# Six raw weight slots in the expert stages, and a first modulation shared by VectorE and TensorE

## The chip, the cores and the metric
The kernel runs on one core of a Trainium2 chip. The metric is device time in microseconds (us) of one execution. TensorE (PE) does the matmuls, VectorE (DVE) and ScalarE (ACT) the elementwise work; GpSimd (POOL) issues small and indexed transfers, SyncE (SP) the bulk ones.

## What is computed
A two-layer trunk over 512 tokens of width 1024, all in float32, with one conditioning vector c:

```python
c_act = silu(c)
for layer in range(2):
    sh1, sc1, g1, sh2, sc2, g2 = split(c_act @ ada_w[layer] + ada_b[layer], 6)
    h = rmsnorm(x, norm_mix[layer]) * (1 + sc1) + sh1
    y = retention(h) if layer == 0 else diff_attention(h, k_shared, v_shared)
    x = x + g1 * y
    h = rmsnorm(x, norm_ffn[layer]) * (1 + sc2) + sh2
    # 16 experts, top 1 of 4 groups, then top 2 of its 4; rows sorted by expert in blocks of 128
    for block, e in blocks:                       # 18 blocks in layer 0, 17 in layer 1 here
        hid = silu(h[block] @ w1[e]) * (h[block] @ w3[e])
        out[block] = hid @ w2[e]
    x = x + g2 * combine(out)
```

Between the layers a shared K/V projection is made from x, with its own norm and modulation.

## The kernel before
**Weights.** Every weight matrix comes as chunks of 128 partitions x 2048 floats (1 MiB). A chunk lands in a raw slot of `RAW` (`RING` = 4 slots), ScalarE rounds it to its high part in `WH` (`split_hi`, L258), VectorE subtracts to get the low part in `WL` (`split_lo`, L265), and TensorE makes three matmuls of each pair of tiles (`mm3`, L270 to L272). `WH` and `WL` have four slots too. `raw_used` counts low parts done and starts at 4; SP issues the load of chunk k when it reaches k+1, so when the low part of chunk k-4 is done. `split_hi` waits for the arrival and, by `pe_steps`, for TensorE to have finished chunk k-4.

**An expert block.** It has 12 chunks: gate, up and down of four each. SP loads gate and up of block b, then down of block b-1 (`expert_load`). TensorE does gate(b), transposes the hidden rows of b-1 in the middle, up(b), the transposes of the next block's tokens (L553), and down(b-1). VectorE multiplies the hidden layer at L708. POOL copies an index (L505), gathers the next block's rows (L508) and scatters the results (L638). There are 16 blocks and as many more as experts have over 128 rows.

**The start of an expert stage.** The norm writes the high parts of the token rows into `AH` (act_hi), 4 x 1024 floats a partition, the low parts into `AL`. After routing, 16 matmuls pick the first block's rows out of them (`pick_tokens`, L547). SP has loaded chunks 0 to 3 during the stage before, and chunks 4 and 5 as soon as the low parts of 0 and 1 are done. Then it waits for the 8 small scatters of slot numbers (L964) and loads the index table (L500); chunk 6 is behind that in its queue. In `AH` nothing is read after the pick until the next norm.

**The first modulation.** It needs shift and scale of the first norm: 2048 columns, four quarters of 512, each with two chunks of `ada_w`. VectorE multiplies each chunk's four parts with the activated c and accumulates (`ada_acc`, L381 and L383); TensorE sums over the partitions with ones (L390) into one row; VectorE adds the bias row (L397); POOL stores the row to memory (L1213) and, after four, broadcasts shift and scale to all partitions (L302, L303). The first norm begins with L324. Twenty-four more quarters are made the same way during the four heads of the retention.

## Time and profile before
| | |
|---|---|
| median of the runs | 2372.66 us (2372.15 to 2382.66) |
| profiled execution, its own time | 2369.24 us |
| its span, first to last instruction | 2367.6 us |
| busy: TensorE, VectorE, ScalarE | 87%, 73%, 54% |
| first modulation and norm | 0 to 73 us |
| four heads | 73 to 536 us |
| expert stage of layer 0 | about 595 to 1260 us |
| combine, K/V, attention | 1262 to 1665 us |
| expert stage of layer 1 | about 1715 to 2334 us |

Busy shares are averages over stages that have different limits; the stage windows are what counts. A busy TensorE may still run at its lower clock.

### The profile page before, as it was taken

The numbers are of one execution on the slowest core, as the hardware profiler recorded it, in microseconds if no ns is written. First come the engines' busy times: TensorE is split into PE (matmuls) and PEld (weight loads), VectorE is DVE, ScalarE is ACT, GpSimd is POOL, SyncE is SP. The second block draws the span as 40 slices with busy tenths as digits, with TensorE's granted clock in tenths as the row PEclk, the third lists the DMA queues.
The fourth block names the chain that finished last, engine by engine and source line by source line (L and its number), as shares of the span: only waits on it lengthen the run. The fifth ranks groups of instructions, "written<-read, shape, count | busy, mean of one in ns | idle before, by whom it ended". The sixth has DMA issues, their size and how long they took to land.

```text
span 2367.6 us, 30437 instructions
## 1 busy us (share of the span) xinstructions
PE 2059.2 (87%) x9424; PEld 1644.8 (69%) x9424; DVE 1736.0 (73%) x1589; ACT 1274.4 (54%) x1200; POOL 296.6 (13%) x297
## 2 busy tenths in 40 slices
PE   1899999996799999999993987777589999999992
PEld 0768686865688878777773775555578887887882
DVE  5858686867588888888886434545668888988984
ACT  1231313233577777777773425444367777777872
POOL 2000000002211111111210000000212112101100
PEclk9999999996899999999996987787689999999996
DMA  8545565644799999999994220102389999999993
GB/s 296 179 169 182 182 205 176 206 157 144 251 363 380 364 355 382 354 355 356 353 363 177 70 82 18 63 18 73 133 296 375 369 372 360 377 371 358 377 367 135
DMA packets 201869, 601.46 MB, mean 254 GB/s; under 512 B 24347, under 2 KB 32667, under 8 KB 201824
## 3 DMA queue, kind: packets, MB, share of 16 engines
q1 hardware_dynamic: 182128, 560.00, 64.8%
q0 software_dynamic: 19696, 40.92, 5.0%
q8 instruction: 22, 0.36, 0.1%
q14 instruction: 23, 0.19, 0.0%
HBM read 592.03 MB, written 28.93 MB: 262 GB/s over the span
## 4 chain that ended last, share of the span: by engine, by line
PE 44%; DMA 22%; DVE 18%; issue 7%; ACT 6%; POOL 1%; DVEq 0%; SPq 0%; ACTq 0%; POOLq 0%
DMA w_raw<-in_moe_w 20%; PE acc L270 10%; PE acc L272 10%; PE acc L271 10%; DVE w_lo L265 7%; ACT w_hi L258 4%; DVE scratch L383 3%; PE aux L270 2%; PE aux L272 2%; PE aux L271 2%; PE aux L1492 2%; ACT w_raw L1390 1%; PE acc L832 1%; DVE small L1753 1%; PE aux L345 1%
## 5 line engine op out<-in xcount | busy, mean ns | idle before, releaser
L265 DVE TENSOR_TENSOR w_lo<-w_raw,w_hi 128x2048 fp32r<-128x2048 f32 x468 | 1066.0, 2289 | 254.9 <-ACT w_hi L258 241.8
L258 ACT ACTIVATE w_hi<-w_raw 128x2048 fp32r<-128x2048 f32 x468 | 895.5, 1917 | 497.5 <-DMA w_raw<-in_moe_w 269.1
L270 PE MATMUL acc<-w_hi,act_hi 128*128 128x512 f32 (+1 forms) x2016 | 780.2, 387 | 45.5 <-DVE w_lo L265 25.4
L272 PE MATMUL acc<-w_hi,act_lo 128*128 128x512 f32 (+1 forms) x2016 | 765.2, 380 | 0.0
L271 PE MATMUL acc<-w_lo,act_hi 128*128 128x512 f32 (+1 forms) x2016 | 765.2, 380 | 0.0
L270 PEld LDWEIGHTS acc<-w_hi,act_hi 128*128 128x128 f32 x2016 | 384.9, 191 | 149.0 <-DVE w_lo L265 42.3
L272 PEld LDWEIGHTS acc<-w_hi,act_lo 128*128 128x128 f32 x2016 | 384.0, 190 | 72.0
L271 PEld LDWEIGHTS acc<-w_lo,act_hi 128*128 128x128 f32 x2016 | 384.9, 191 | 65.9
L270 PE MATMUL aux<-w_hi,act_hi 128*128 128x512 f32 x560 | 224.1, 400 | 12.9 <-DVE act_lo L686 10.4
L271 PE MATMUL aux<-w_lo,act_hi 128*128 128x512 f32 x560 | 219.6, 392 | 0.0
L272 PE MATMUL aux<-w_hi,act_lo 128*128 128x512 f32 x560 | 219.4, 392 | 0.0
L638 POOL DMA_INDIRECT y_tok<-scratch x35 | 51.3, 1467 | 933.3 <-ACT scratch L630 907.4
L383 DVE SCALAR_TENSOR_TENSOR scratch<-w_raw,small,scratch 128x512 f32<-128x512 f32 x196 | 147.4, 752 | 10.5 <-DVE scratch L383 3.2
L270 PEld LDWEIGHTS aux<-w_hi,act_hi 128*128 128x128 f32 x560 | 105.9, 189 | 39.6 <-issue 10.9
L272 PEld LDWEIGHTS aux<-w_hi,act_lo 128*128 128x128 f32 x560 | 105.9, 189 | 22.6
L271 PEld LDWEIGHTS aux<-w_lo,act_hi 128*128 128x128 f32 x560 | 106.1, 190 | 20.8
L345 PE MATMUL aux<-table,scratch 128*128 128x128 f32 x160 | 36.3, 404 | 73.2 <-DVE scratch L332 73.2
L345 PEld LDWEIGHTS aux<-table,scratch 128*128 128x128 f32 x160 | 30.2, 215 | 80.0 <-DVE scratch L332 79.7
L508 POOL DMA_INDIRECT scratch<-x_hat,scratch x35 | 75.0, 2142 | 45.8 <-POOL scratch L505 25.4
L1571 PEld LDWEIGHTS aux<-scratch,w_raw 128*128 128x128 f32 x160 | 30.8, 278 | 47.7 <-ACT w_raw L1396 42.3
L1571 PE MATMUL aux<-scratch,w_raw 128*128 x160 | 38.5, 396 | 28.8 <-ACT w_raw L1396 28.7
L390 PE MATMUL aux<-scratch,ones 128*1 128x512 f32 x56 | 31.9, 654 | 32.0 <-DVEq L385 16.0
(229 smaller groups left out, 1612.3 us busy)
## 6 DMA issues: line engine op xcount, KB each, us to landing
w_raw<-in_moe_w SPq DMA_DIRECT2D x420, 1024.0 KB, 7.0
w_raw<-in_ada_w SPq DMA_DIRECT2D x48, 1024.0 KB, 5.2
w_raw<-in_ret_w_in SPq DMA_DIRECT2D x24, 1024.0 KB, 5.2
w_raw<-in_kv_ada_w SPq DMA_DIRECT2D x8, 1024.0 KB, 5.2
w_raw<-in_ret_w_out SPq DMA_DIRECT2D x8, 1024.0 KB, 5.0
x_hat<-scratch POOLq DMA_DIRECT2D x16, 512.0 KB, 6.7
w_raw<-in_kv_w SPq DMA_DIRECT2D x8, 1024.0 KB, 6.6
scratch<-y_tok SPq DMA_DIRECT2D x6, 1024.0 KB, 7.2
```

What stands on the lines that cost most here:

```text
L258: eng.activation(WH[:, wslot, :], RAW[:, rslot, :], ACT.Copy).then_inc(hi_done, 1)
L265: eng.tensor_tensor(WL[:, wslot, :], RAW[:, rslot, :], WH[:, wslot, :].bitcast(F32), ALU.subtract).then_inc(raw_used, 1)
L270: nc.tensor.matmul(out_ap, ah, wh, start=first, stop=False)
L271: nc.tensor.matmul(out_ap, ah, wl, start=False, stop=False)
L272: return nc.tensor.matmul(out_ap, al, wh, start=False, stop=last)
L345: last = nc.tensor.transpose(AUX[:, q, (k % 4) * P:(k % 4 + 1) * P], hr[:, k * P:(k + 1) * P], ident)
L383: o.step(dve.scalar_tensor_tensor(ACC1[buf], w, s, ACC1[buf], ALU.mult, ALU.add))
L390: nc.tensor.matmul(AUX[0:1, 3, :], ONES[:, 0:1], ACC1[buf], start=True, stop=True).then_inc(ada_ps, 1)
L508: pool.indirect_dma_start(out=XR, out_offset=None, in_=x_hat[layer], in_offset=bass.IndirectOffsetOnAxis(ap=GATHER_IDX, axis=0), bounds_ch ...
L638: pool.indirect_dma_start(out=y_tok[layer], out_offset=bass.IndirectOffsetOnAxis(ap=SCATTER_IDX, axis=0), in_=YS, in_offset=None, bounds_c ...
L1492: last = nc.tensor.matmul(AUX[:, PV_BANK[t], :], ST[:, at_:at_ + P], V1[:, m, :], start=(m == 0), stop=(m == t))
L1571: last = nc.tensor.matmul(AUX[:, 2 + p, 0:P], EE[u % 3][:, 1, k * P:(k + 1) * P], v, start=(k == 0), stop=(k == qb))
```

## The change
The expert stages get six raw slots (`MOE_RING`): the two new ones, `RAW_AH`, lie over `AH`. The load of chunk k waits for the low part of chunk k-6, and chunks 4 and 5 of a stage, the first that use the new slots, wait for the pick (`picked`) instead. The split slots stay four. The first two K/V chunks go to slots that are free earlier. In the first modulation, VectorE accumulates the even chunks, TensorE multiplies the odd ones in fp32 with c broadcast over 128 columns, and adds VectorE's sum with broadcast ones, so that all partitions hold the row; the bias comes as one broadcast of 1 MB, and the add writes shift and scale in place. `pre_dve` and `pre_pe` free the raw slots of these eight chunks; `raw_used` gets their eight at the end. The later modulation stores wait for their landing behind the store rather than ahead of the next bias load; the counts of `row_out` are four lower. The diff below is cut to its core, most context lines included.

```diff
@@ -47,6 +47,7 @@
 RING = 4
+MOE_RING = 6
@@ -94,7 +95,9 @@
+ah_at = (nc.sbuf_base + 31) // 32 * 32
 AH = sb("act_hi", [P, KD, T], F32R)
+RAW_AH = nc.alloc_sbuf_tensor_at("w_raw_more", [P, MOE_RING - RING, 2048], F32, offset=ah_at)
@@ -134,7 +137,7 @@
 GATE = sc(8448, 1024)
-ROWS0 = SC[0:1, 8448:8448 + 4 * 512]
+BIAS0 = sc(8448, 2048)
...
@@ -159,6 +162,7 @@
 cact_done, ada_ready, ada_ps = sem("cact_done"), sem("ada_ready"), sem("ada_ps")
+pre_dve, pre_pe = sem("pre_dve"), sem("pre_pe")
@@ -241,28 +245,34 @@
 def moe_arrived(layer, n0, slot):
-    at = C_MOE0 // RING
-    return at if layer == 0 else n0 * (MOE_CHUNKS // RING) + (at + [7, 5, 4, 0][slot])
+    at = C_MOE0 // RING if slot < RING else 0
+    if layer == 0:
+        return at
+    return n0 * (MOE_CHUNKS // MOE_RING) + (at + [7, 5, 4, 0, 0, 0][slot])
+def raw_slot(s):
+    return RAW[:, s, :] if s < RING else RAW_AH[:, s - RING, :]
 def load_chunk(eng, slot, src, kt, used):
         eng.sem_inc(sp_held, 1)
-    eng.dma_start(RAW[:, slot, :].rearrange("p (k n) -> p k n", k=kt), src).then_inc(raw_arrived[slot], 16)
+    eng.dma_start(raw_slot(slot).rearrange("p (k n) -> p k n", k=kt), src).then_inc(raw_arrived[slot], 16)
 def split_hi(eng, rslot, wslot, arrived, steps):
         eng.wait_ge(pe_steps, steps)
-    eng.activation(WH[:, wslot, :], RAW[:, rslot, :], ACT.Copy).then_inc(hi_done, 1)
+    eng.activation(WH[:, wslot, :], raw_slot(rslot), ACT.Copy).then_inc(hi_done, 1)
 def split_lo(eng, rslot, wslot, arrived, steps, hi):
     eng.wait_ge(hi_done, hi)
-    eng.tensor_tensor(WL[:, wslot, :], RAW[:, rslot, :], WH[:, wslot, :].bitcast(F32),
+    eng.tensor_tensor(WL[:, wslot, :], raw_slot(rslot), WH[:, wslot, :].bitcast(F32),
 def mm3(out_ap, ah, al, wh, wl, first, last):
@@ -298,7 +308,7 @@
     if n == 0:
-        hold(pool, row_out, 64)
+        return
@@ -320,7 +330,7 @@
 def norm_dve_rows(dve, n, t, o):
     if t == 0:
-        dve.wait_ge(mod_in, 48 * (n + 1))
+        dve.wait_ge(mod_in, 48 * n + 16)
...
@@ -390,17 +399,51 @@
 def ada_row(dve, q):
-    first = isinstance(q, int)
-    bias = ROWS0[:, q * 512:(q + 1) * 512] if first else ROW
     dve.wait_ge(ada_ps, q + 1)
-    dve.wait_ge(bias_in, 64 if first else (q + 1) * 16)
-    dve.tensor_tensor(bias, AUX[0:1, 3, :], bias, ALU.add).then_inc(row_ready, 1)
+    dve.wait_ge(bias_in, (q + 1) * 16)
+    dve.tensor_tensor(ROW, AUX[0:1, 3, :], ROW, ALU.add).then_inc(row_ready, 1)
+def first_ada_dve(dve, o, q):
+    slot = 2 * q % RING
+    dve.wait_ge(raw_arrived[slot], 16 * (2 * q // RING + 1))
+    if q >= 2:
+        dve.wait_ge(ada_ps, q - 1)
+    for k in range(4):
+        w, s = RAW[:, slot, k * 512:(k + 1) * 512], cT[:, k:k + 1]
+        if k == 0:
+            o.step(dve.tensor_scalar(ACC1[q % 2], w, s, None, ALU.mult))
+        else:
+            o.step(dve.scalar_tensor_tensor(ACC1[q % 2], w, s, ACC1[q % 2], ALU.mult, ALU.add))
+    dve.sem_inc(pre_dve, 1)
+    dve.sem_inc(ada_ready, 1)
+def first_ada_pe(pe, q):
+    slot = (2 * q + 1) % RING
+    pe.wait_ge(raw_arrived[slot], 16 * ((2 * q + 1) // RING + 1))
+    for k in range(4):
+        last = nc.tensor.matmul(AUX[:, q, :], cT[:, 4 + k:5 + k].to_broadcast([P, P]), RAW[:, slot, k * 512:(k + 1) * 512],
+                                start=(k == 0), stop=False)
+    last.then_inc(pre_pe, 1)
+    pe.wait_ge(ada_ready, q + 1)
+    nc.tensor.matmul(AUX[:, q, :], ONES[:, 0:1].to_broadcast([P, P]), ACC1[q % 2], start=False, stop=True).then_inc(ada_ps, 1)
+def first_ada_row(dve, o, q):
+    v = norm_views(0)
+    half = v["B" if q < 2 else "S"][:, (q % 2) * 512:(q % 2 + 1) * 512]
+    dve.wait_ge(ada_ps, q + 1)
+    if q == 0:
+        dve.wait_ge(bias_in, 64)
+    o.step(dve.tensor_tensor(half, AUX[:, q, :], BIAS0[:, q * 512:(q + 1) * 512], ALU.add))
+    dve.sem_inc(row_ready, 1)
 def ada_store(pool, q, bias, flat):
-    hold(pool, row_out, q * 16)
     pool.dma_start(ada_rows[flat, :], ROW).then_inc(row_out, 16)
+    hold(pool, row_out, q * 16 + (-48))
 def head_half(h, j):
@@ -489,10 +532,10 @@
-def expert_chunk(sp, layer, what, q, expert, used):
+def expert_chunk(sp, layer, what, q, expert, slot, used):
     src = io[W_OF[what]][layer:layer + 1, ds(expert, 1), q * 256:(q + 1) * 256, :]
-    load_chunk(sp, q, src.rearrange("o e (k p) n -> p (o e k) n", p=P), 2, used)
+    load_chunk(sp, slot, src.rearrange("o e (k p) n -> p (o e k) n", p=P), 2, used)
 def index_load(sp, layer):
@@ -513,14 +556,16 @@
 def first_load(sp, layer, c0, base):
     for i in range(8):
-        used = c0 + (i + 1)
+        used = c0 + (i + 1) if i < RING else c0 + (i - 1) if i >= MOE_RING else None
+        if i == RING:
+            sp.wait_ge(picked, 2 * layer + 2)
                 sp.wait_ge(x_done, X_DONE[4])
-        expert_chunk(sp, layer, ["gate", "up"][i // 4], i % 4, 0, used)
+        expert_chunk(sp, layer, ["gate", "up"][i // 4], i % 4, 0, i % MOE_RING, used)
@@ -528,14 +573,14 @@
     for i in range(8):
-        expert_chunk(sp, layer, ["gate", "up"][i // 4], i % 4, expert, C + (i + 1))
+        expert_chunk(sp, layer, ["gate", "up"][i // 4], i % 4, expert, (i + 2) % MOE_RING, C + (i - 1))
     for i in range(4):
-        expert_chunk(sp, layer, "down", i, before, C + (8 + i + 1))
+        expert_chunk(sp, layer, "down", i, before, (8 + i + 2) % MOE_RING, C + (8 + i - 1))
 def last_load(sp, layer, c0, n, expert):
     for i in range(4):
-        expert_chunk(sp, layer, "down", i, expert, n * MOE_CHUNKS + (c0 - 4) + (i + 1))
+        expert_chunk(sp, layer, "down", i, expert, (i + 2) % MOE_RING, n * MOE_CHUNKS + (c0 - 4) + (i - 1))
 def pick_tokens(pe, layer, n):
...
@@ -688,15 +733,16 @@
 def block_at(layer, n0, s0, b, j):
     S = b * MOE_CHUNKS + (s0 - 4 + j)
-    return j % RING, b * 3 + (moe_arrived(layer, n0, j % RING) + j // RING), S
+    slot = (j - 4) % MOE_RING
+    return slot, b * 2 + (moe_arrived(layer, n0, slot) + (j - 4) // MOE_RING + 1), S
 def block_hi(act, layer, n0, s0, b, j):
     slot, arrived, S = block_at(layer, n0, s0, b, j)
-    split_hi(act, slot, slot, arrived, free_steps(S))
+    split_hi(act, slot, j % RING, arrived, free_steps(S))
 def block_lo(dve, layer, n0, s0, b, j):
     slot, arrived, S = block_at(layer, n0, s0, b, j)
-    split_lo(dve, slot, slot, arrived, free_steps(S), S + 1)
+    split_lo(dve, slot, j % RING, arrived, free_steps(S), S + 1)
 def silu_gate(act, s_gate):
@@ -1144,7 +1190,9 @@
         q = m // 2
-        load_chunk(sp, m % RING, k_rows(io["ada_w"][0:1, :, q * 512:(q + 1) * 512], 4, m % 2), 4, m + 1)
+        if m >= RING:
+            sp.wait_ge(pre_pe if m % 2 else pre_dve, m // 2 - 1)
+        load_chunk(sp, m % RING, k_rows(io["ada_w"][0:1, :, q * 512:(q + 1) * 512], 4, m % 2), 4, None)
@@ -1186,7 +1234,7 @@
             sp.wait_ge(x_done, X_DONE[2] - TT + 3)
-        load_chunk(sp, KV_SLOT[m], k_rows(kv[:, :, u * 512:(u + 1) * 512], 4, q), 4, c0 + (m + 2 if m >= 3 else 4))
+        load_chunk(sp, KV_SLOT[m], k_rows(kv[:, :, u * 512:(u + 1) * 512], 4, q), 4, c0 + (m + 2 if m >= 3 else m - 1 if m < 2 else 4))
@@ -1206,12 +1254,9 @@
-    for q in range(4):
-        pool.dma_start(ROWS0[:, q * 512:(q + 1) * 512], io["ada_b"][0:1, q * 512:(q + 1) * 512]).then_inc(bias_in, 16)
-    for q in range(4):
-        hold(pool, row_ready, q + 1)
-        pool.dma_start(ada_rows[q:q + 1, :], ROWS0[:, q * 512:(q + 1) * 512]).then_inc(row_out, 16)
     norm_pool(pool, 0)
+    pool.dma_start(BIAS0, io["ada_b"][0:1, 0:2048].broadcast_to([P, 2048])).then_inc(bias_in, 64)
+    hold(pool, row_ready, 4)
@@ -1233,7 +1278,7 @@
                 with pool.If(h < 1):
-                    hold(pool, row_out, 96)
+                    hold(pool, row_out, 32)
     def moe_prelude(n, gate_row):
...
@@ -1425,8 +1470,10 @@
 def _(pe):
     pe.wait_ge(table_in, 16)
+    pe.wait_ge(cact_done, 1)
     for q in range(4):
-        ada_sum(pe, q, q % 2)
+        first_ada_pe(pe, q)
+    pe.wait_ge(row_ready, 4)
@@ -1607,10 +1654,11 @@
     for q in range(4):
-        ada_acc(dve, o, q, q % 2, [(2 * q) % RING, (2 * q + 1) % RING], [(2 * q) // RING + 1, (2 * q + 1) // RING + 1])
+        first_ada_dve(dve, o, q)
         if q:
-            ada_row(dve, q - 1)
-    ada_row(dve, 3)
+            first_ada_row(dve, o, q - 1)
+    first_ada_row(dve, o, 3)
+    dve.sem_inc(raw_used, PRE_CHUNKS)
...
```

## Rows read from the trace of the kernel before

**Rows 1.** The page's chain that ended last, by line.
```profile
DMA w_raw<-in_moe_w 20%; PE acc L270 10%; PE acc L272 10%; PE acc L271 10%; DVE w_lo L265 7%; ACT w_hi L258 4%; DVE scratch L383 3%; PE aux L270 2%; PE aux L272 2%; PE aux L271 2%; PE aux L1492 2%; ACT w_raw L1390 1%; PE acc L832 1%; DVE small L1753 1%; PE aux L345 1%
```

**Rows 2.** Windows: length, busy PE, PEld, DVE, ACT, POOL, clock, DMA share, GB/s.
```profile
650.00:1240.00 590.00, 580.12 (x2642) 470.42 (x2641) 504.00 (x265) 436.46 (x279) 95.61 (x64) 1.00 0.98 363
1750.00:2310.00 560.00, 554.82 (x2549) 456.42 (x2549) 482.53 (x253) 420.45 (x269) 87.43 (x60) 1.00 0.98 366
...
1828.00:1928.00 100.00, 100.00 (x466) 83.22 (x466) 86.46 (x47) 74.79 (x47) 14.04 (x11) 1.00 1.00 371
```

**Rows 3.** Instructions of L708 in each expert stage: durations, first and last start.
```profile
L708 DVE TENSOR_TENSOR scratch<-acc,scratch x17: 1216/1218/1222, 658.5 to 1233.0; 128x1024 f32<-128x1024 f32 x17
...
L708 DVE TENSOR_TENSOR scratch<-acc,scratch x16: 1217/1218/1219, 1773.9 to 2303.6; 128x1024 f32<-128x1024 f32 x16
```

**Rows 4.** Timeline of VectorE, two successive blocks of layer 1.
```profile
1808.39 1.22 DVE L708 TENSOR_TENSOR scratch<-acc,scratch 128x1024 f32<-128x1024 f32 x1
...
1842.87 1.22 DVE L708 TENSOR_TENSOR scratch<-acc,scratch 128x1024 f32<-128x1024 f32 x1
```

**Rows 5.** The chain in order of time, layer 0: start, us, what.
```profile
986.50 1.93 ACT w_hi L258
...
988.46 2.30 DVE w_lo L265
...
990.89 8.32 DMA w_raw<-in_moe_w
```

**Rows 6.** Transfers into w_raw, 650 to 1240 us.
```profile
DMA to landing us min/median/max: 4.7/7.1/9.9
```

**Rows 7.** Windows at the stage starts: length, clock, DMA share, GB/s.
```profile
613.00:625.00 12.00, 0.72 1.03 411
1727.00:1739.00 12.00, 1.00 1.02 408
```

**Rows 8.** Timeline of the first modulation and norm (idle before, releaser).
```profile
9.50 0.49 DVE L381 TENSOR_SCALAR scratch<-w_raw,small 128x512 f32<-128x512 f32 x1 [8.07 <-ACT small L1303]
...
37.58 1.86 PE L390 MATMUL aux<-scratch,ones 128*1 128x512 f32 x2 [5.57 <-DVE scratch L397]
...
39.48 0.68 DVE L397 TENSOR_TENSOR scratch<-aux,scratch 1x512 f32<-1x512 f32 x1 [2.05 <-PE aux L390]
...
51.16 1.23 DVE L324 SCALAR_TENSOR_TENSOR scratch<-scratch 128x1024 f32<-128x1024 f32 x1 [11.00 <-DMA scratch<-ada_rows]
...
68.92 1.90 ACT L258 ACTIVATE w_hi<-w_raw 128x2048 fp32r<-128x2048 f32 x1
```

**Rows 9.** Timeline of SP, PE and ACT at the start of layer 0's experts.
```profile
566.32 0.37 SPq L252 DMA_DIRECT2D w_raw<-in_moe_w  x1
602.55 0.37 SPq L500 DMA_DIRECT2D scratch<-slot_ids  x1
...
590.42 0.39 PE L547 MATMUL aux<-act_lo,pick 128*128 128x512 f32 x1
...
602.44 1.92 ACT L258 ACTIVATE w_hi<-w_raw 128x2048 fp32r<-128x2048 f32 x1 [0.84 <-PE acc L272]
613.92 1.91 ACT L258 ACTIVATE w_hi<-w_raw 128x2048 fp32r<-128x2048 f32 x1 [9.56 <-DMA w_raw<-in_moe_w]
```

**Rows 10.** Window over the first transfers: length, clock, DMA share, GB/s.
```profile
3.00:36.00 33.00, 1.00 1.05 372
```

**Rows 11.** The chain in order of time, fp32 matmuls in the second head.
```profile
253.69 6.70 PE aux L1492 x15
```

**Rows 12.** Gathers of L508: instructions, and their transfers from issue to landing.
```profile
L508 POOL DMA_INDIRECT scratch<-x_hat,scratch x35: 1038/2347/3132, 611.8 to 2282.2; - x35
...
DMA to landing us min/median/max: 6.5/8.6/10.1
```

**Rows 13.** Timeline of POOL and PE, one block of layer 0.
```profile
959.13 2.84 POOL L508 DMA_INDIRECT scratch<-x_hat,scratch  x1 [1.07 <-issue]
...
972.66 1.03 PE L553 MATMUL aux<-table,scratch 128*128 128x128 f32 x8
```

More of the change, by code:

```diff
@@ L148, in build_trunk @@
         slot_ids = [nc.dram_tensor(f"slot_ids{i}", (Y_BLOCKS * P, 1), I32, kind="Internal").ap() for i in range(2)]
-        raw_arrived = [sem(f"raw_arrived{s}") for s in range(RING)]
+        raw_arrived = [sem(f"raw_arrived{s}") for s in range(MOE_RING)]
         raw_used = sem("raw_used")
@@ L1270, in moe @@
                 return N
-            hold(pool, row_out, 16 * HALVES)
+            hold(pool, row_out, 16 * (HALVES - 4))
             hold(pool, x_put, 32)
```

11 lines of the change are left out of this document (5 added, 6 removed).

## The prediction
> **What bounds the kernel now.** I read the page's chain first: it gives a fifth of the span to transfers of expert weights [rows 1]. Then the windows by stage. In the two expert stages TensorE is busy for 580.12 of 590 us and 554.82 of 560 us while the DMA share is 0.98; in 1828 to 1928 us TensorE never rests, and DMA moves 371 GB/s [rows 2]. So two limits lie close together. How close is read from the hidden-layer product (L708), which runs once per expert block. In layer 0 its 17 runs from 658.5 to 1233.0 us make 16 periods of 35.91 us; in layer 1 its 16 runs from 1773.9 to 2303.6 us make 15 periods of 35.31 us. [Rows 3] give the ends and counts. The run at 1808.39 us is followed by the next 34.48 us later, where TensorE hardly waits [rows 4]. I take 34.5 us as TensorE's own pace. The excess is 1.41 x 16 = 22.6 us and 0.81 x 15 = 12.2 us, 34.8 us together.
>
> Why it waits is in the chain of work: ScalarE's high part (1.93 us), VectorE's low part (2.30 us), then at once a transfer (8.32 us), and round again [rows 5]. The transfer is issued only when the low part of the chunk four before it is done. At TensorE's pace a chunk takes 34.5 / 12 = 2.87 us. The high part of chunk k may start when TensorE has finished chunk k-4 (four split slots); the low part that frees the raw slot of chunk k-4 ended 1.93 + 2.30 + about 0.3 = 4.5 us after TensorE finished k-8. So a transfer has 4 x 2.87 - 4.5 = 7.0 us. The landings of layer 0 have a median of 7.1 us and a longest of 9.9 us [rows 6]: every second chunk is late, and a late one can't be caught up.
>
> Is that the memory's limit or only too few transfers in flight? A mean of 7.1 us at 2.95 us per chunk is 2.4 in flight. At the two stage starts, where four chunks are queued together, the same kind of transfer ran at 411 and 408 GB/s for 12 us [rows 7]. TensorE's pace needs 363 x 35.91 / 34.5 = 378 GB/s in layer 0 and 366 x 35.31 / 34.5 = 375 in layer 1 (rates from [rows 2]). The memory can do it.
>
> The first 73 us are the other place. VectorE alone multiplies all eight modulation chunks (from 9.50 us on), the last sum of TensorE starts at 37.58, its row is added at 39.48, and then a store to memory and two broadcasts back keep VectorE idle for 11.00 us until 51.16 us, where the norm begins [rows 8].
>
> **The change, part by part.** *Six raw slots.* The wait moves from chunk k-4 to k-6, so a transfer has 6 x 2.87 - 4.5 = 12.7 us, above the longest landing of 9.9 [rows 6]. Nothing else of a block changes: same splits, same four split slots, same matmuls, so its floor stays 34.5. When transfers keep ahead they queue against each other until landing and supply balance; with up to four or more in flight the supply is the 408 to 411 GB/s of [rows 7], 8% over the need. I take 34.6 us per period: (35.91 - 34.6) x 16 + (35.31 - 34.6) x 15 = 21.0 + 10.6 = 31.6 us. The bounds: 34.8 us if nothing is ever late; if the supply stays at the 371 GB/s that DMA gave at share 1.00 [rows 2], the periods are 363 x 35.91 / 371 = 35.14 and 366 x 35.31 / 371 = 34.83, and the gain 12.3 + 7.2 = 19.5 us.
>
> The Trainium skill speaks against this part: HBM Reference, Specifications, puts the effective bandwidth at about 358 GB/s per core, though it adds that a core streaming alone measures well above that. By the 358 there would be no gain at all; by the trace, which holds 363 over 590 us already and 408 for 12 us, there is room, and the trace decides.
>
> *Slots over act_hi.* Chunks 4 and 5 of a stage now wait on SP for the token picking. Behind that wait stand the index load and every later chunk. Before, chunk 4 or 5 went out at 566.32; now they go when the last pick matmul (590.42) is done, at about 590.9. The high part of chunk 5 is taken at 602.44, as soon as TensorE frees a split slot, so it has 11.5 us against a longest landing of 9.9. Two transfers at 411 GB/s end about 596 and 599. The index load is issued at 602.55, when the slot numbers are stored; the wait moves before it but ends earlier, so it isn't delayed, and chunk 6, behind it, still reaches ScalarE at about 613.92. That stall of the stage start stays [rows 9]. The transfers' cost is 0; if the two transfers slow the small stores of slot numbers, up to 1 us per layer. At the stage end the last chunks and the first two of the K/V projection go out earlier; K/V waits for the norm anyway, so 0, with up to 2 us per layer to win in the last down projection (one transfer less in series).
>
> *First modulation.* VectorE keeps half: 4 of 8 chunks. TensorE multiplies the other half in fp32, 128 columns wide, four matmuls and the sum per quarter, and the result lies on all partitions, so 4 stores and 2 broadcasts go. A 1 MB broadcast of the bias is added. Now the transfers set the end: 8 chunks (8.39 MB), x (2.10), bias (1.05), gain (0.52) and the table (0.20) are 12.26 MB; 3 to 36 us moved 372 GB/s, 12.28 MB [rows 10]. SP waits for pre_dve and pre_pe before chunks 4 to 7; behind these waits are x, the later chunks and the head's loads. The first four chunks with gain, bias and table are 5.96 MB, some 16 us of transfer, and VectorE and TensorE should release chunks 4 and 5 at about 14 and 19 us, so the queue doesn't run dry. Chunk 7 lands at 36.0 us. Then four matmuls and a sum. An fp32 matmul of this size is two records; 15 records in a head take 6.70 us, so one takes 0.89 us at the upper clock [rows 11]. The lone sum at 37.58 took 1.86 us after 5.57 us of rest, the lower clock [rows 8]. Five are 4.4 us at 2.4 GHz, 8.9 us at 1.2. TensorE rests before chunk 7 (x and chunk 6 come between), so it starts slow and rises on the way: I take 6.5. With 0.4 us of hand-overs, the add of 0.68 and 0.2, the norm starts at 36.0 + 6.5 + 1.3 = 43.8 instead of 51.16: 7.4 us. Bounds: 9.5 (fast clock) and 5.0 (slow throughout).
>
> Later steps move along. VectorE frees raw_used by eight only after the last row, so the head's first four loads leave at 43.8 rather than 26 to 36; the first is wanted where ScalarE split it at 68.92, now 61.5, 17.7 us later, and lands in some 10. If that cover were gone, each us would be paid. POOL's rope and bias loads come behind row_ready 4, earlier than now. The x statistics of ScalarE wait for x, which is ahead of chunks 6 and 7 in the queue. TensorE's wait for row_ready 4 has only the transposes behind it, which need these rows. The later modulation stores keep their order (one store landed, then the next bias load): 0. The first and last times of this paragraph are in [rows 8].
>
> **Sum.** The profiled execution took 2369.24 us, span 2367.6, 3.4 below the shown median of 2372.66. 2369.2 - 31.6 - 7.4 = 2330.2, so 2330 us.
>
> **The rivals.** (a) *The supply stays at 371 GB/s.* For it: share 1.00 in a stretch that DMA might have limited itself. Against: 408 GB/s in the same kind of transfer, and TensorE without rest in that stretch. Time 2369.2 - 19.5 - 7.4 = 2342. (b) *No expert gain.* The memory gives the present 363 to 366 GB/s on average whatever is queued; only the modulation pays: 2362, 0.45% under the median. (c) *The modulation gains nothing*, because x and the bias crowd the chunks out or TensorE stalls each quarter at the slow clock: 2369.2 - 31.6 = 2338. (d) *Slower.* A deeper SP queue delays POOL's gather of the next block's rows. Its landing takes 8.6 us at the median, 10.1 at most; issued at 959.13 it is wanted at 972.66 [rows 13], so there are 13.5 us. Beyond that each us is paid in 33 blocks. To cancel 39 us and lose 12 more it would have to add 1.5 us per block past the slack, a landing of 15 us. Against: no gather took over 10.1, the ones issued into the full queue at 611.8 us included [rows 12]. Time 2385.
>
> **How the numbers follow.** Forecast 0.69; (a) 0.15; (c) 0.08; (b) 0.05; (d) 0.03. The likeliest gives 2330. Its own bounds run from 2369.2 - 34.8 - 9.5 - 4 (stage ends) = 2321 to 2342 of (a); another execution can lie 3 us higher or some lower, and (a) can come with a modulation gain of 5. So 2318 to 2347 leaves out (b), (d) and a tail, 1 to 2 in 10. This kernel's times can be told apart to about 0.5% (12 us): faster by more 0.92, within 0.05, slower 0.03.
>
> **What would show it.** Periods of L708 of 34.5 to 34.8 us in both layers, TensorE busy over 99% of the expert stages at some 375 GB/s, landings longer than now (8 to 11 us) with few waits of ScalarE for them. The two stage starts as they are, chunk 6 late. The norm's first operation at 42 to 46 us, with chunk 7 landed near 36. Wrong would be: landings of 12 us and more with TensorE still waiting (a, b), chunk 5 of a stage after its turn, TensorE waiting for transposes behind the gather (d), or a norm that starts after 48 us (c).

## The result

| | changed kernel | kernel before, same chip |
|---|---|---|
| median | 2340.12 us (2337.18 to 2341.66, 4 runs) | 2377.66 us (2372.15 to 2382.67, 4 runs) |
| ratio | 0.9841, interval 0.9809 to 0.9873 | |
| profiled execution, its own time | 2341.39 us | 2369.24 us |
| its span | 2339.8 us | 2367.6 us |

The forecast was 2330 us, range 2318 to 2347: the sign and the range hold, the number is 10 us too low, and one step priced at nothing was not nothing. The gain between the medians is 37.5 us (1.6%, and the interval leaves out 1), between the two profiled spans 27.8 us: the profiled execution of the kernel before was a short one of its kind. On two other chips the gains between the medians were 38.0 and 27.1 us, the changed kernel taking 2331.73 and 2336.35 us and the kernel before 2369.75 and 2363.47, so differences of a few us are told only from kernels of one chip.

The chain of the page of the changed kernel, by line. L280 to L282 are `mm3`, which were L270 to L272.
```profile
PE 76%; DVE 9%; DMA 5%; issue 5%; ACT 2%; POOL 1%; SPq 0%; DVEq 0%; ACTq 0%; POOLq 0%
PE acc L280 17%; PE acc L282 17%; PE acc L281 17%; PE aux L280 5%; PE aux L281 5%; PE aux L282 5%; PE aux L1539 2%; DVE scratch L392 1%; PE aux L598 1%; PE aux L619 1%; ACT w_raw L1435 1%; PE acc L878 1%; DVE small L1801 1%; DMA w_raw<-in_ada_w 1%; PE aux L355 1%
```
The transfer of expert weights, first with 20% in [rows 1], is gone from this list; three matmul lines hold half of the chain.

Windows of the changed kernel in the two expert stages (length, busy PE, PEld, DVE, ACT, POOL, clock, DMA share, GB/s) and the instructions of the hidden-layer product (L754, was L708) in each:
```profile
664.00:1215.00 551.00, 551.00 (x2561) 458.85 (x2560) 490.00 (x256) 424.14 (x273) 98.41 (x64) 1.00 1.00 378
1760.00:2276.00 516.00, 516.00 (x2398) 429.62 (x2397) 458.77 (x240) 397.09 (x256) 85.11 (x60) 1.00 1.00 378
```
```profile
L754 DVE TENSOR_TENSOR scratch<-acc,scratch x17: 1215/1217/1218, 663.8 to 1215.0; 128x1024 f32<-128x1024 f32 x17
...
L754 DVE TENSOR_TENSOR scratch<-acc,scratch x16: 1215/1218/1218, 1759.8 to 2276.6; 128x1024 f32<-128x1024 f32 x16
```
TensorE is busy without a gap in both windows, where [rows 2] had 580.12 of 590 and 554.82 of 560. The periods are (1215.0 - 663.8) / 16 = 34.45 us and (2276.6 - 1759.8) / 15 = 34.45 us, against 35.91 and 35.31 from [rows 3]. That is 23.3 + 12.9 = 36.2 us gained.

Timelines of TensorE and VectorE in the first modulation of the changed kernel (start, duration, engine, line, tiles, idle before and its releaser), then the window in which the transfers ran dry:
```profile
15.07 6.74 PE L426 MATMUL aux<-w_raw,small 128*128 128x512 f32 x8 [15.07 <-DMA w_raw<-in_ada_w]
...
22.51 3.60 PE L426 MATMUL aux<-w_raw,small 128*128 128x512 f32 x8
...
37.66 5.71 PE L426 MATMUL aux<-w_raw,small 128*128 128x512 f32 x8 [5.92 <-DMA w_raw<-in_ada_w]
43.21 1.02 PE L430 MATMUL aux<-scratch,ones 128*128 128x512 f32 x2
```
```profile
44.27 0.69 DVE L439 TENSOR_TENSOR scratch<-aux,scratch 128x512 f32<-128x512 f32 x1 [5.48 <-PE aux L430]
45.21 1.23 DVE L334 SCALAR_TENSOR_TENSOR scratch<-scratch 128x1024 f32<-128x1024 f32 x1 [0.25 <-DVE scratch L439]
```
```profile
21.00:24.00 3.00, 3.00 (x8) 1.38 (x7) 1.06 (x2) 0.00 (x0) 0.00 (x0) 1.00 0.72 196
```
The norm starts at 45.21 us, 5.95 us before the 51.16 of [rows 8]. The eighth chunk landed at 37.66; four matmuls on it, the sum and the hand-overs took the other 7.55.

The start of layer 0's expert stage in the changed kernel: SyncE's queue, then ScalarE's high parts and TensorE's waits.
```profile
586.48 0.88 SPq L262 DMA_DIRECT2D w_raw_more<-in_moe_w  x2
604.54 0.37 SPq L543 DMA_DIRECT2D scratch<-slot_ids  x1
```
```profile
597.47 1.92 ACT L268 ACTIVATE w_hi<-w_raw_more 128x2048 fp32r<-128x2048 f32 x1 [8.18 <-DMA w_raw_more<-in_moe_w]
608.12 1.91 ACT L268 ACTIVATE w_hi<-w_raw_more 128x2048 fp32r<-128x2048 f32 x1 [8.74 <-DMA w_raw_more<-in_moe_w]
616.93 1.91 ACT L268 ACTIVATE w_hi<-w_raw 128x2048 fp32r<-128x2048 f32 x1 [6.90 <-DMA w_raw<-in_moe_w]
```
```profile
590.64 0.47 PE L280 MATMUL acc<-w_hi,act_hi 128*128 128x512 f32 x1 [2.42 <-issue]
612.51 0.79 PE L280 MATMUL acc<-w_hi,act_hi 128*128 128x512 f32 x1 [6.37 <-DVE w_lo L275]
621.32 0.51 PE L280 MATMUL acc<-w_hi,act_hi 128*128 128x512 f32 x1 [3.33 <-DVE w_lo L275]
```
And there, from issue to landing: chunks 4 and 5, then the eight scatters of slot numbers (L1010, was L964), then the same scatters in layer 1, then two windows of layer 0.
```profile
DMA to landing us min/median/max: 11.0/16.1/21.2
```
```profile
L1010 POOL DMA_INDIRECT slot_ids<-scratch,small x8: 954/974/2141, 582.0 to 593.0; - x8
...
DMA to landing us min/median/max: 3.8/10.4/11.9
```
```profile
DMA to landing us min/median/max: 2.3/8.4/9.1
```
```profile
586.00:597.00 11.00, 7.89 (x31) 5.96 (x31) 3.31 (x2) 1.62 (x2) 8.10 (x9) 0.84 0.84 135
597.00:608.00 11.00, 9.14 (x41) 7.24 (x39) 2.29 (x1) 1.92 (x1) 0.00 (x0) 1.00 1.03 145
```
The kernel before at this place: its scatters, a window, its first expert matmul and its first hidden product; then that product in the changed kernel.
```profile
DMA to landing us min/median/max: 3.2/4.0/5.4
...
590.00:601.00 11.00, 7.89 (x31) 6.00 (x30) 3.72 (x3) 2.94 (x3) 8.53 (x9) 0.84 0.38 8
...
595.02 0.47 PE L270 MATMUL acc<-w_hi,act_hi 128*128 128x512 f32 x1 [2.42 <-issue]
...
629.27 1.22 DVE L708 TENSOR_TENSOR scratch<-acc,scratch 128x1024 f32<-128x1024 f32 x1
```
```profile
634.01 1.21 DVE L754 TENSOR_TENSOR scratch<-acc,scratch 128x1024 f32<-128x1024 f32 x1
```
This is the step that failed. Before, the scatters landed in 4.0 us at the median (5.4 at most). Now the chunks of 1 MiB leave in the middle of them. Chunk 5 is 21.2 us under way, the scatters 10.4, and the index load, which waits for them, leaves 13.9 us after the first expert matmul instead of 7.5 (602.55 in [rows 9], first expert matmul at 595.02). In 597 to 608 us the DMA engines show a share of 1.03 and move 145 GB/s: occupied, but slow. The first hidden product comes 43.4 us after the first expert matmul (634.0 against 590.64), before 34.2; in layer 1 it is 33.7 against 29.4. That costs 9.1 + 4.2 = 13.3 us.

**The balance of the 27.8 us between the spans**: norm -5.9; heads and routing +1.5 (first expert matmul at 590.64 against 595.02); stage start of layer 0 +9.1; its first block +0.6; its periods -23.3; between the stages 0; stage start of layer 1 +4.2; its first blocks -0.4; its periods -12.9; the end -0.8.

### The profile page after: what moved, and what is told of

The parts are those of the page before. It is cut to its first block, busy times and chain, and to the rows that moved or that the text cites. A ratio compares the mean times of both kernels' runs of the same rounds, so it can differ in the third digit from the quotient of the medians.

```text
span 2339.8 us, 30507 instructions
## 1 busy us (share of the span) xinstructions
PE 2065.0 (88%) x9456; PEld 1662.1 (71%) x9456; DVE 1725.2 (74%) x1573; ACT 1272.6 (54%) x1200; POOL 289.4 (12%) x288
## 4 chain that ended last, share of the span: by engine, by line
PE 76%; DVE 9%; DMA 5%; issue 5%; ACT 2%; POOL 1%; SPq 0%; DVEq 0%; ACTq 0%; POOLq 0%
PE acc L280 17%; PE acc L282 17%; PE acc L281 17%; PE aux L280 5%; PE aux L281 5%; PE aux L282 5%; PE aux L1539 2%; DVE scratch L392 1%; PE aux L598 1%; PE aux L619 1%; ACT w_raw L1435 1%; PE acc L878 1%; DVE small L1801 1%; DMA w_raw<-in_ada_w 1%; PE aux L355 1%
## 5 line engine op out<-in xcount | busy, mean ns | idle before, releaser
L275 DVE TENSOR_TENSOR w_lo<-w_raw,w_hi 128x2048 fp32r<-128x2048 f32 x328 | 748.1, 2288 | 116.0 <-ACT w_hi L268 98.5
L268 ACT ACTIVATE w_hi<-w_raw 128x2048 fp32r<-128x2048 f32 x328 | 627.6, 1917 | 376.3 <-PE acc L282 163.2
L280 PE MATMUL acc<-w_hi,act_hi 128*128 128x512 f32 (+1 forms) x2016 | 777.6, 386 | 41.5 <-DVE w_lo L275 22.1
L282 PE MATMUL acc<-w_hi,act_lo 128*128 128x512 f32 (+1 forms) x2016 | 766.7, 380 | 0.0
L280 PEld LDWEIGHTS acc<-w_hi,act_hi 128*128 128x128 f32 x2016 | 386.1, 192 | 129.6 <-issue 36.8
L282 PEld LDWEIGHTS acc<-w_hi,act_lo 128*128 128x128 f32 x2016 | 385.6, 191 | 71.8
L275 DVE TENSOR_TENSOR w_lo<-w_raw_more,w_hi 128x2048 fp32r<-128x2048 f32 x140 | 321.0, 2293 | 116.5 <-ACT w_hi L268 116.5
L268 ACT ACTIVATE w_hi<-w_raw_more 128x2048 fp32r<-128x2048 f32 x140 | 268.2, 1916 | 80.8 <-PE acc L282 32.5
L280 PE MATMUL aux<-w_hi,act_hi 128*128 128x512 f32 x560 | 222.2, 397 | 5.8 <-DVE act_lo L731 5.8
L282 PE MATMUL aux<-w_hi,act_lo 128*128 128x512 f32 x560 | 219.4, 392 | 0.0
L683 POOL DMA_INDIRECT y_tok<-scratch x35 | 35.3, 1009 | 923.7 <-ACT scratch L675 870.8
L392 DVE SCALAR_TENSOR_TENSOR scratch<-w_raw,small,scratch 128x512 f32<-128x512 f32 x168 | 126.3, 752 | 9.0 <-DVE scratch L392 2.8
L280 PEld LDWEIGHTS aux<-w_hi,act_hi 128*128 128x128 f32 x560 | 106.0, 189 | 27.3 <-issue 6.2
L282 PEld LDWEIGHTS aux<-w_hi,act_lo 128*128 128x128 f32 x560 | 105.9, 189 | 22.3
L548 POOL COPY scratch<-scratch 128x1 int32 (+1 forms) x35 | 70.3, 2008 | 41.7 <-DMA scratch<-slot_ids 28.4
```

The costliest lines, as they stand in the source:

```text
L268: eng.activation(WH[:, wslot, :], raw_slot(rslot), ACT.Copy).then_inc(hi_done, 1)
L275: eng.tensor_tensor(WL[:, wslot, :], raw_slot(rslot), WH[:, wslot, :].bitcast(F32), ALU.subtract).then_inc(raw_used, 1)
L280: nc.tensor.matmul(out_ap, ah, wh, start=first, stop=False)
L282: return nc.tensor.matmul(out_ap, al, wh, start=False, stop=last)
L392: o.step(dve.scalar_tensor_tensor(ACC1[buf], w, s, ACC1[buf], ALU.mult, ALU.add))
L548: pool.tensor_copy(GATHER_IDX, IDX[:, ds(b, 1)]).then_inc(gather_idx_set, 1)
```

## The experiments

Twelve runs of nine kernels, four on each of three chips, with runs of the kernel before on each chip. Between chips, and between single executions on one, the same code differs by several us: the last weight split of the heads starts at 513.7 to 519.8 us in kernels whose heads and first norm are alike. A gain below that is read from medians of one chip or from the stretch where it arises. "First product" is the time from the first expert matmul to the first hidden product.

### The two halves apart

**mod_only** is the kernel before with the first modulation alone; **ring_only** has the six raw slots alone:
```diff
 # mod_only
+                if m >= RING:
+                    sp.wait_ge(pre_pe if m % 2 else pre_dve, m // 2 - 1)
-                load_chunk(sp, m % RING, ..., 4, m + 1)
+                load_chunk(sp, m % RING, ..., 4, None)
 # ring_only
+MOE_RING = 6
-                expert_chunk(sp, layer, ["gate", "up"][i // 4], i % 4, expert, C + (i + 1))
+                expert_chunk(sp, layer, ["gate", "up"][i // 4], i % 4, expert, (i + 2) % MOE_RING, C + (i - 1))
```


> The kernel before with the first modulation alone changed. Both theories: the norm starts near 45.2 us as in the changed kernel (51.16 before) and the four heads follow, so the span falls by 5 to 6 us, a ratio of 0.9975. If the later reordering of POOL's waits costs something in the heads (the changed kernel's first expert matmul came only 4.4 us earlier), that shows here too and the gain is 4 to 5 us. The expert stages keep periods of 35.9 and 35.3 us.

> The kernel before with the six raw slots alone. Theory (the two starts pay 9.1 and 4.2 us for chunks 4 and 5 leaving beside the scatters of slot numbers): periods of 34.45 us, 36 us won, 13 us lost at the two starts, so 22 to 24 us faster, ratio 0.990 to 0.991. Rival (the loss at the starts comes from something that the modulation part or the earlier schedule brought): the first L708 of layer 0 comes 34 us after the first expert matmul, as before, and the kernel is 33 us or more faster, ratio 0.986.

Kernel before on this chip: 2363.78 us (2352.65 to 2374.94, 17 runs). mod_only: 2365.19 (2353.01 to 2379.74, 10 runs), ratio 0.9996 (0.9968 to 1.0024). ring_only: 2339.15 (2335.64 to 2342.11, 4 runs), ratio 0.9879 (0.9845 to 0.9914), periods 34.45 in both layers, first products 39.4 and 33.0: 24.6 us faster, where 22 to 24 were expected.

ring_only carries what the medians can show. Its stage starts are late too, with the scatters at 8.8 and 5.6 us, so the modulation isn't the cause of that. In mod_only the norm starts at 44.59 us and the first split of the heads is 6.5 us earlier than before (62.41 against 68.92), but the median doesn't show it. Two things hide it. The periods of a four-slot kernel scatter (here 35.84 and 35.59 on average), its times spread over 27 us, and an interval from -7.6 to +5.7 us holds the expected 6. And its profiled execution lost 3.2 us in one attention stretch, where the granted clock fell; the section on the hardware shows such a place. mod_only alone doesn't settle what the modulation is worth. What speaks for it is the trace: the last split of the heads starts at 520.3 and 520.8 us in the two kernels without this part, ring_only and the kernel before, and at 513.7 to 519.8 us in the nine profiles that have it and load x at the old place.

### The stage start

**start_kept**: the changed kernel, but chunks 4 and 5 of a stage take raw slots 0 and 1 as before the change, and chunks 6 and 7, which go out behind the index load, are the first over `AH`. **index_first**: the changed kernel with the index load ahead of chunks 4 and 5.
```diff
 # start_kept
+STAGE_SLOT = [0, 1, 4, 5, 2, 3]
-                used = c0 + (i + 1) if i < RING else c0 + (i - 1) if i >= MOE_RING else None
-                if i == RING:
+                used = c0 + (i + 1) if i < MOE_RING else None
+                if i == MOE_RING:
                     sp.wait_ge(picked, 2 * layer + 2)
-                expert_chunk(..., 0, i % MOE_RING, used)
+                expert_chunk(..., 0, i if i < RING else STAGE_SLOT[i - RING], used)
 # (the first two K/V loads wait as in the kernel before; arrival counts follow)
 # index_first
                 if i == RING:
                     sp.wait_ge(picked, 2 * layer + 2)
+                    index_load(sp, layer)
...
-                if i == 5:
-                    index_load(sp, layer)
```


> The changed kernel, but chunks 4 and 5 of a stage go to raw slots 0 and 1 as before (they leave before the routing), and chunks 6 and 7, which are behind the index load anyway, to the two slots over the high parts. Theory of the collision: the scatters land in 4.2 and 3.1 us again, the index load leaves 7.5 us after the first expert matmul instead of 13.9, the first hidden product comes 34 us (layer 0) and 29.5 us (layer 1) after the first expert matmul, and 13 us more are won than by the changed kernel, ratio 0.978 to 0.980. Rival (a deeper queue of transfers makes the starts slow whatever goes first): starts stay at 43 and 34 us, and the ratio stays at 0.984.

> The changed kernel with the wait for the slot numbers and the index load ahead of chunks 4 and 5, which so leave some 12 us later than in the changed kernel. Theory of the collision: the scatters land in about 4 us again, the index load leaves 7.5 us after the first expert matmul, chunk 4 lands some 10 us behind it, and the first hidden product of layer 0 comes 39 to 41 us after the first expert matmul, earlier than the 43.4 of the changed kernel though two chunks left later. Rival (the loss is only that the two chunks leave late): it gets worse by up to 12 us, 50 us or more after the first expert matmul.

start_kept: 2330.29 us (2327.06 to 2332.30, 6 runs), ratio 0.9845 (0.9819 to 0.9871); first products 35.1 and 31.6; periods 34.45. index_first, one execution: 2337.35 us; first products 40.4 and 36.7; scatters at 3.9 and 3.2 us. The starts of start_kept are back near the old ones (34.2 and 29.4), which refutes its rival; its ratio is not the 0.978 to 0.980 expected.

Both bring the scatters back to their old time, each by keeping the 1 MiB transfers away from them, so it is shown that these slow the scatters. Only start_kept saves the time. index_first holds chunks 4 and 5 back until the scatters are done: in layer 1 ScalarE takes the high part of chunk 4 at 1704.29, 14.9 us after the first expert matmul, in the changed kernel 4.6 us after it. In layer 1 that is worse than the collision (36.7 against 33.7), and in layer 0 no better than ring_only on the same chip (40.4 against 39.4). start_kept takes away both the slow scatters and the late departure of chunks 4 and 5; how the loss divides between the two isn't shown.

**start_kept_b** and **changed_b** are the same two kernels again, on one chip; **changed_again** is the changed kernel on a third.

> The changed kernel as it is, once more, on the chip of the versions it is compared with. The earlier execution showed 2340 us, periods of 34.45 us and first hidden products 43.4 and 33.7 us after the first expert matmul. If the 12 us between it and the version with moved slots are the stage starts, it is again 2338 to 2343, with the small stores of slot numbers landing at 8 to 12 us; if they were the spread from chip to chip, it comes out near 2330 here.

> The changed kernel, as one corner of a square of four on one chip (chunks 4 and 5 moved or kept, x ahead of the seventh modulation chunk or behind the last). So far it took 2340 us on one chip and 2332 on another, with first hidden products 43.4 and 39.0 us (first expert stage) and 33.7 and 32.9 us (second) after the first expert matmul. Expected here: 2331 to 2341, first hidden products at 39 to 43 and 33 to 34 us.

> The version with chunks 4 and 5 in slots 0 and 1, on the same chip as the changed kernel. If the stage starts are what the forecast missed, its first hidden products come 35.1 and 31.6 us after the first expert matmul, 5 to 10 us less than in the changed kernel over both layers, and the time is 4 to 10 us below it. Rival: the 12 us seen across two calls were chip and execution, the difference of the two is under 2 us.

changed_again: 2331.73 us (2330.39 to 2337.34, 6 runs), ratio 0.9837 (0.9810 to 0.9865), first products 39.0 and 32.9; expected was 2338 to 2343, so part of the 12 us seen between the chips was indeed chip and execution. Its scatters land in 8.6 and 8.0 us all the same. changed_b: 2336.35 (2334.27 to 2340.56, 6 runs), ratio 0.9886 (0.9852 to 0.9920), 40.0 and 32.5. start_kept_b: 2327.90 (2326.68 to 2333.66, 6 runs), ratio 0.9850 (0.9816 to 0.9884), 34.1 and 29.8. On one chip the moved slots are worth 8.45 us between the medians, and 4.63 us in the pair with x loaded last (the table further down). From the first expert matmul on the profiles say (40.0 - 34.1) + (32.5 - 29.8) = 8.6 and, for the other pair, (41.2 - 34.4) + (35.8 - 29.9) = 12.7, though the profiled execution of x_last_only is the longest of its six. So the late starts cost 4.6 to 8.5 us between medians, and 9 to 13 in single profiles.

Part of the gain is given back earlier, at the norm ahead of the experts. Its first operation on VectorE, in changed_b and in start_kept_b:
```profile
536.20 1.22 DVE L334 SCALAR_TENSOR_TENSOR scratch<-scratch 128x1024 f32<-128x1024 f32 x1 [0.25 <-DMA scratch<-ada_rows]
```
```profile
537.51 1.23 DVE L335 SCALAR_TENSOR_TENSOR scratch<-scratch 128x1024 f32<-128x1024 f32 x1 [2.51 <-DMA scratch<-ada_rows]
```
It waits for the broadcasts of shift and scale. In start_kept_b chunk 4 leaves just ahead of them, at 525.83 us, as it did in the kernel before; in the changed kernel it doesn't. This wait is 1.3 to 2.7 us in all eight profiles where chunk 4 leaves early and at most 0.25 us in the six others, and it puts off the first expert matmul. The old place is not free either.

The stage start of layer 0 in start_kept_b, SyncE and ScalarE, the scatters' landing, and two windows:
```profile
596.46 0.37 SPq L544 DMA_DIRECT2D scratch<-slot_ids  x1
596.88 6.96 SPq L263 DMA_DIRECT2D w_raw_more<-in_moe_w  x2
```
```profile
594.17 1.92 ACT L269 ACTIVATE w_hi<-w_raw 128x2048 fp32r<-128x2048 f32 x1 [6.03 <-PE acc L283]
596.91 1.92 ACT L269 ACTIVATE w_hi<-w_raw 128x2048 fp32r<-128x2048 f32 x1 [0.82 <-PE acc L283]
608.19 1.91 ACT L269 ACTIVATE w_hi<-w_raw_more 128x2048 fp32r<-128x2048 f32 x1 [9.37 <-DMA w_raw_more<-in_moe_w]
```
```profile
DMA to landing us min/median/max: 3.1/3.9/5.8
```
```profile
586.00:597.00 11.00, 8.58 (x34) 6.94 (x35) 2.58 (x3) 3.04 (x3) 6.93 (x8) 0.84 0.38 9
597.00:608.00 11.00, 10.69 (x48) 8.51 (x46) 3.81 (x2) 1.83 (x1) 1.27 (x2) 1.00 0.88 263
```
The scatters have the engines to themselves (9 GB/s in 586 to 597 us). The index load leaves at 596.46, 7.0 us after the first expert matmul, and ScalarE waits only for TensorE until chunk 6, whose 9.4 us of rest stand in [rows 9] too.

### What the depth does

**wait_five** and **wait_four** are start_kept with the wait of the steady blocks moved back:
```diff
-                expert_chunk(..., STAGE_SLOT[(i + 4) % MOE_RING], C + (i - 1))
+                expert_chunk(..., STAGE_SLOT[(i + 4) % MOE_RING], C + (i + 0))   # wait_five
+                expert_chunk(..., STAGE_SLOT[(i + 4) % MOE_RING], C + (i + 1))   # wait_four
 # (the loads of down and of the last block likewise)
```


> Moved slots as before, six raw slots, but each expert chunk of a steady block waits for the low part of the chunk five before it instead of six, so that at most five transfers are under way. What a transfer is allowed is then 5 x 2.87 - 4.5 = 9.9 us instead of 12.7. If the former period of 35.9 and 35.3 us came from too few transfers in flight, five already suffice or nearly: periods of 34.45 to 34.8 us, time within 10 us of the version with moved slots (2330 to 2340). Rival: the memory's supply at a given moment, not the depth, sets the pace, and then it doesn't matter how deep the wait is: 34.45 in any case.

> The same with a wait for the chunk four before: six slots of memory, four in use, 7.0 us for a transfer that takes 7.1 at the median. If the depth is the cause, the periods go back to 35.9 us (first expert stage) and 35.3 us (second), 0.9 to 1.5 us more per block, 27 to 40 us in all: 2357 to 2370. Rival: the gain came from something else in the new layout (which slot follows which, the place over the picked rows), and the periods stay at 34.45.

One execution each, on one chip: wait_five 2333.61 us, wait_four 2368.53 us. The hidden product in both stages, of wait_four:
```profile
L757 DVE TENSOR_TENSOR scratch<-acc,scratch x17: 1217/1218/1220, 658.9 to 1223.2; 128x1024 f32<-128x1024 f32 x17
...
L757 DVE TENSOR_TENSOR scratch<-acc,scratch x16: 1216/1218/1222, 1764.1 to 2302.7; 128x1024 f32<-128x1024 f32 x16
```
and of wait_five:
```profile
L757 DVE TENSOR_TENSOR scratch<-acc,scratch x17: 1217/1218/1220, 659.1 to 1210.4; 128x1024 f32<-128x1024 f32 x17
...
L757 DVE TENSOR_TENSOR scratch<-acc,scratch x16: 1217/1218/1220, 1750.6 to 2267.4; 128x1024 f32<-128x1024 f32 x16
```
wait_four: (1223.2 - 658.9) / 16 = 35.27 and (2302.7 - 1764.1) / 15 = 35.91 us. wait_five: 34.45 in both. With everything else of the six-slot layout in place, the wait alone decides, and one more slot than four already gives it all: the periods account for 0.82 x 16 + 1.46 x 15 = 35.0 us, and the two executions differ by 34.9. The slow averages don't belong to a layer (35.91 and 35.31 before, 35.84 and 35.59 in mod_only, 35.27 and 35.91 here), nor is there one slow pace: the single periods of the kernel before lie between 33.2 and 37.9 us, those of the changed kernel between 34.44 and 34.46.

The wait itself stands in the view of wait_four, 650 to 1240 us, idle time of ScalarE by what ended it, for the first four raw slots and for the two over `AH`:
```profile
  DMA w_raw<-in_moe_w: 60.6, 72
...
  DMA w_raw_more<-in_moe_w: 48.6, 50
```
122 of its 200 splits there wait for their transfer; in the changed kernel and in wait_five none does.

The landings say why five suffice. Transfers into the first four raw slots, 650 to 1240 us, from issue to landing: of the changed kernel, then of wait_four, then of wait_five.
```profile
DMA to landing us min/median/max: 4.8/6.9/9.6
```
```profile
DMA to landing us min/median/max: 4.7/7.0/9.8
```
```profile
DMA to landing us min/median/max: 5.1/7.2/8.9
```
They are nearly the same whatever the wait; those into the two slots over `AH` have medians of 6.9, 6.3 and 7.2 us and land in 9.3 at most. By the prediction's estimate a wait of four allows 7.0 us, the median; five allows 9.9, above the longest of wait_five; six allows 12.7.

### x behind the last modulation chunk

**x_last_only** is the changed kernel with x loaded last; **best_x_last** and **best_b** have this and the moved slots.
```diff
-                if m == PRE_CHUNKS - 3:
+                if m == PRE_CHUNKS - 1:
                     sp.dma_start(X[:, :, :], ...).then_inc(x_in, 16)
```


> The changed kernel with both findings applied: chunks 4 and 5 of a stage take raw slots 0 and 1 as before the change (6 and 7 lie over the picked rows' high parts), and x is loaded behind the eighth modulation chunk instead of ahead of the seventh. If the norm's start hangs on the landing of the last modulation chunk, that chunk lands some 5 us earlier (about 32.5 instead of 37.7), x lands last at about 37, and the norm starts at 39 to 41 us instead of 45.2; the stage starts are those of the version that only moved the two slots (first hidden product 35 and 31 to 32 us after the first expert matmul). Together some 16 us under the changed kernel, 4 to 5 under the version that only moved the slots: 2323 to 2328. Rival: x is itself needed so early (statistics of the norm) that loading it last gives the 5 us back, the norm starts at 44 to 46 and the time is 2329 to 2331.

> The changed kernel with x loaded behind the last modulation chunk and nothing else changed. The norm's first operation at 38 us instead of 45.2 and the first split of the heads at 57 instead of 63.0, as in the version with both edits; if nothing gives this back, 5 to 6 us below the changed kernel. Rival: the heads' first loads, or a lower clock, give it back before the routing, and the time is within 2 us of the changed kernel.

> Both edits. If the two are independent, the gains add: 10 to 16 us below the changed kernel of this call, 5 to 6 below the version with the slots moved alone, around 2322.

best_x_last: 2323.42 us (2319.81 to 2335.75, 6 runs), ratio 0.9814 (0.9782 to 0.9846), 8.3 under changed_again of its chip. Some 16 us were expected; the changed kernel had taken 8 us less on this chip than on the first. The third chip has all four corners (kernel before there 2363.47):

| | x ahead of chunk 6 | x last |
|---|---|---|
| chunks 4, 5 over `AH` | changed_b 2336.35 | x_last_only 2328.02 (2325.81 to 2333.89), 0.9846 (0.9811 to 0.9880) |
| chunks 4, 5 in slots 0, 1 | start_kept_b 2327.90 | best_b 2323.39 (2321.90 to 2326.58), 0.9830 (0.9796 to 0.9863) |

Both edits are worth 12.96 us, singly 8.45 and 8.33; x last is worth 8.33 in one row and 4.51 in the other, and the 5 to 6 expected lies between. x_last_only starts its norm at 37.20 us and the heads' first split at 56.14, as expected (38 and 57); its first expert matmul comes 4.2 us before that of changed_b, so the 8.33 between the medians is more than this part alone shows. Both edits together are the fastest version, 1.7% under the kernel before of its chip.

Timelines of TensorE and VectorE in best_b:
```profile
32.12 3.70 PE L427 MATMUL aux<-w_raw,small 128*128 128x512 f32 x8 [1.48 <-DMA w_raw<-in_ada_w]
35.66 1.02 PE L431 MATMUL aux<-scratch,ones 128*128 128x512 f32 x2
```
```profile
37.66 1.23 DVE L335 SCALAR_TENSOR_TENSOR scratch<-scratch 128x1024 f32<-128x1024 f32 x1 [0.25 <-DVE scratch L440]
40.03 0.16 DVE L338 RECIPROCAL small<-small 128x1 f32<-128x1 f32 x1 [1.14 <-ACT small L329]
```
The last modulation chunk lands 5.5 us earlier (32.12 against 37.66). TensorE rests 1.48 us for it instead of 5.92, and its four matmuls run at the upper clock (3.70 us against 5.71; granted clock 1.00 in 31 to 37 us, against 0.68 in 36 to 45 us of the changed kernel). The norm starts at 37.66 and then waits 1.14 us for the statistics of x. The first split of the heads is at 56.59 us, 6.1 before changed_b (62.73). All of it reaches the end of the heads: at their last split best_b is still 6.3 us ahead (508.37 against 514.68), and its first expert matmul comes 5.5 us before that of start_kept_b (583.99 against 589.50).

## Why the prediction was right or wrong

**What bounds the kernel: right in the number, half right in the words.** TensorE's own pace was taken as 34.5 us and is 34.45. The condition (allowed time 7.0 against a median landing of 7.1) is borne out by wait_four and wait_five. But "too few transfers in flight" was the wrong picture. After the change 6.9 us per 2.87 us is 2.4 in flight, as before. The deeper ring doesn't keep more under way; it lets a late transfer be late. The forecast that landings would grow to 8 to 11 us is refuted; they stayed at 6.9.

**The expert periods: gain too small by 4.6 us.** Forecast 34.6 us per block and 31.6 us, measured 34.45 and 36.2. The 0.1 us allowed for lateness wasn't needed. It is 1.4 above the upper bound of 34.8, because TensorE's pace is 0.05 us below the 34.5 that the bound used.

**The memory.** Rival (a), the supply stays at 371 GB/s, is refuted: 378 over 551 and 516 us without a rest of TensorE, at the same DMA share of 1.00. A share of 1.00 was no sign of a limit. The Trainium skill (HBM Reference, Specifications) gives about 358 GB/s per core and says that a core streaming alone measures well above it. The trace agrees with the second part.

**Slots over act_hi: this step failed.** The forecast said "The transfers' cost is 0" with up to 1 us per layer if the small stores were slowed, that the index load "isn't delayed", and that chunk 6 still reaches ScalarE at 613.92. Measured: 9.1 + 4.2 us in the first profile, 8.45 and 4.63 us for both layers between medians on one chip; the index load 13.9 us after the first expert matmul instead of 7.5; chunk 6 at 616.93, where the rest of the kernel was 4.4 us earlier. The working compared the issue time of the two chunks with the need of ScalarE and took the landings of a quiet queue (9.9 at most). It didn't ask what else was in the DMA engines between 586 and 600 us. Its 566.32 is the departure of chunk 5; chunk 4 had left at 532.9 us, just ahead of the broadcasts of the norm's shift and scale, for which VectorE then waited 1.34 us. That wait is gone in the changed kernel, and the sum didn't price it either. The scatters were in the profile, and so was a DMA share of 0.38 at 8 GB/s from 590 to 601 us in the kernel before.

**First modulation: right mechanism, 1.5 us short.** Norm at 45.21 instead of 43.8. The arithmetic behind the landing was good (7.55 us against 7.8). The landing was 1.7 late, 37.66 against 36.0. The trace offers a reason that no run tested: the first quarter on TensorE ran partly at the lower clock (6.74 us for eight records that take 3.60 to 3.70 at the upper), freed its slot at 21.8 instead of the 14 to 19 counted, and the queue moved 196 GB/s from 21 to 24 us. The sentence "so the queue doesn't run dry" was wrong. Rival (c), no gain, fails by its own sign, a norm that starts after 48 us. That time taken off at this place reaches the end is shown by x_last_only; for the modulation part itself it isn't, as mod_only's interval holds 0 and 6 us alike.

**Heads: 0 forecast, 1.5 us lost up to the first expert matmul.** The lead falls from 5.9 us at the heads' first split to 3.1 at their last, 2.2 of it in one place of low clock (below), and rises to 4.4 where the norm no longer waits for its broadcasts. The later loads aren't the cause: index_first and best_b carry their whole lead to the last split of the heads.

**Rivals (b) and (d).** No expert gain: refuted by the periods. The gather: 8.5 us at the median and 9.7 at most, before 8.6 and 10.1 [rows 12], refuted.

**Sum.** Forecast -39.0, measured -27.8. The difference of 11.2 is 13.3 for the stage starts, 1.5 for the modulation, 1.5 for the heads and 0.2 for the first blocks, less 4.6 for the periods and 0.8 for the end (11.1). That the number was only 10 us off is partly luck: the missed cost of the stage starts is set off in part by periods better than forecast. And against the same chip's median the gain is 37.5 us, beside the 39.0 forecast, because the kernel before took 2377.66 there and not the 2369 that the sum started from. With the stage starts mended the kernel took 2330.29 us on one chip and 2327.90 on another, and with x last 2323.4 on two.

## What to carry to other kernels

Compare the time that a ring allows a transfer with the longest landing, not the median: once it is above that, more depth gives nothing (a wait of five did what six did), and at the median more than half of the splits waited for their transfer. When a transfer is moved, list what lies in the DMA engines at its new time, small indexed stores above all, and who waits for these; where it would meet them, choose which chunk goes into which slot so that it leaves at a clear time, and price that time too. Order the first loads by what still has to be computed from them: the chunk with matmuls behind it goes ahead of the one that only needs statistics.
